# Two experts' weight blocks interleaved in a new order, and six raw places with four low-half places instead of seven with three

## What was changed

The units of BIG and FEW are mixed: in a group of one pair the order was B B B B F F F F F F B B, and is B B B F B F F F F B F B. The rings go from seven raw and three low-half places to six and four, and VectorE splits unit j+3 where it split j+2, at the same step as ScalarE. TensorE does the turn of FEW after a1 of BIG and not after a0; both fold_in come a unit or more further behind their low_half; ScalarE's silu of FEW and second low_half, and the splits of FEW's turned product, change places accordingly.

```diff
@@ -131,9 +131,9 @@
 SPLITS = CHUNKS
 RAW = 3
 HALVES = 4
-ERAW = 7
+ERAW = 6
 EHI = 4
-ELO = 3
+ELO = 4
 
 
 def last_of_unit(unit):
@@ -515,7 +515,7 @@
         selT_ready = sem("selT_ready")
         e_raw = [sem(f"e_raw{i}") for i in range(ERAW)]
         e_hi = sem("e_hi")
-        e_full = [sem(f"e_full{i}") for i in range(3)]
+        e_full = [sem(f"e_full{i}") for i in range(ELO)]
         e_used = [sem(f"e_used{i}") for i in range(ELO)]
         gathered = sem("gathered")
         xg_high = sem("xg_high")
@@ -539,10 +539,13 @@
         UP = ("a0", "a1", "b0", "b1")
         EUNITS = []
         for g in range(EG):
-            EUNITS += [(BIG, g, u) for u in UP]
+            EUNITS += [(BIG, g, "a0"), (BIG, g, "a1"), (BIG, g, "b0")]
             if g >= 1:
-                EUNITS += [(FEW, g - 1, "d0"), (FEW, g - 1, "d1")]
-            EUNITS += [(FEW, g, u) for u in UP] + [(BIG, g, "d0"), (BIG, g, "d1")]
+                EUNITS.append((FEW, g - 1, "d0"))
+            EUNITS.append((BIG, g, "b1"))
+            if g >= 1:
+                EUNITS.append((FEW, g - 1, "d1"))
+            EUNITS += [(FEW, g, "a0"), (FEW, g, "a1"), (FEW, g, "b0"), (BIG, g, "d0"), (FEW, g, "b1"), (BIG, g, "d1")]
         EUNITS += [(FEW, EG - 1, "d0"), (FEW, EG - 1, "d1")]
         PAIRS = EXPERTS // 2
         NEU = len(EUNITS)
@@ -1218,12 +1221,14 @@
 
                     for g in range(EG):
                         up(BIG, g, "a0")
+                        up(BIG, g, "a1")
                         if g >= 1:
                             turn(FEW, g - 1)
-                        for part in UP[1:]:
-                            up(BIG, g, part)
+                        up(BIG, g, "b0")
                         if g >= 1:
                             down(FEW, g - 1, "d0")
+                        up(BIG, g, "b1")
+                        if g >= 1:
                             down(FEW, g - 1, "d1")
                         else:
                             with pe.If(pair > 0):
@@ -1237,16 +1242,16 @@
                         turn(BIG, g)
                         up(FEW, g, "a1")
                         up(FEW, g, "b0")
-                        fold_in(g, 0)
-                        up(FEW, g, "b1")
                         if g == EG - 1:
                             with pe.If(pair < PAIRS - 1):
                                 pe.wait_ge(e_gtl, it * G2 + G2 - 1 + BEGUN)
                                 gather_big(0, 2 * pair)
                                 gather_big(1, 2 * pair)
                         down(BIG, g, "d0")
+                        fold_in(g, 0)
+                        up(FEW, g, "b1")
+                        down(BIG, g, "d1")
                         fold_in(g, 1)
-                        down(BIG, g, "d1")
                     with pe.If(pair < PAIRS - 1):
                         pe.wait_ge(xg_ready, 3 * it + 5)
                     turn(FEW, EG - 1)
@@ -1591,10 +1596,10 @@
                             with act.If(pair < PAIRS - 1):
                                 split(it + 1, j + 3 - NEU)
                         if kind == BIG:
-                            if part == "a0" and g >= 1:
-                                turned_high(FEW, g - 1)
                             if part == "a1":
                                 silu(BIG, g)
+                                if g >= 1:
+                                    turned_high(FEW, g - 1)
                             if part == "b1" and g == 0:
                                 with act.If(pair < 1):
                                     high_of_few(it)
@@ -1604,10 +1609,10 @@
                                         act.copy(selT[:, to:to + 2, :].rearrange("p e s -> p (e s)"), ps[4 + b][:]) \
                                             .then_inc(selT_ready, 1)
                             if part == "d0":
-                                low_half(g, 1)
                                 if g == EG - 1:
                                     with act.If(pair < PAIRS - 1):
                                         high_of_big(it + 1)
+                                silu(FEW, g)
                             if part == "d1" and g == EG - 1:
                                 turned_high(FEW, g)
                                 with act.If(pair < PAIRS - 1):
@@ -1618,7 +1623,7 @@
                             if part == "a1":
                                 low_half(g, 0)
                             if part == "b1":
-                                silu(FEW, g)
+                                low_half(g, 1)
                             if part == "d0" and g == EG - 1:
                                 keep_output(BIG)
                     keep_output(FEW)
@@ -2089,6 +2094,7 @@
             step(dve.tensor_copy(order_i[:], byplace[0:1, 5, :]))
             TS(npass_i[:], rt[0:1, 128:129], 1.0, None, ALU.add).then_inc(npass_ready, 1)
             split(0, 1)
+            split(0, 2)
             dve.wait_ge(npass_ready, 1)
             npass = dve.value_load(npass_i[0:1, 0:1], min_val=1, max_val=2)
             dve.sem_clear(vec_order)
@@ -2124,8 +2130,8 @@
                         ins.then_inc(x_added, 1)
 
                 with dve.If(p > 0):
-                    split(p * PAIRS, 0)
-                    split(p * PAIRS, 1)
+                    for first in range(3):
+                        split(p * PAIRS, first)
                 with dve.Fori(0, PAIRS) as pair:
                     it = p * PAIRS + pair
 
@@ -2156,13 +2162,13 @@
                         dve.tensor_copy(ysb[:, kind, 512:1024], ps[5 + 2 * kind][:]).then_inc(y_kept, 1)
 
                     for j, (kind, g, part) in enumerate(EUNITS):
-                        if j + 2 < NEU:
-                            split(it, j + 2)
+                        if j + 3 < NEU:
+                            split(it, j + 3)
                         else:
                             with dve.If(pair < PAIRS - 1):
-                                split(it + 1, j + 2 - NEU)
+                                split(it + 1, j + 3 - NEU)
                         if kind == BIG:
-                            if part == "a0" and g >= 1:
+                            if part == "a1" and g >= 1:
                                 turned_low(FEW, g - 1)
                             if part == "b1":
                                 gated(BIG, g)
```

## The computation

```python
def _swiglu(h, w1, w3, w2):
    return (jax.nn.silu(h @ w1) * (h @ w3)) @ w2

def _moe(h, router_w, router_b, w1, w3, w2):        # w1, w3: 8 x 1024 x 3584, w2: 8 x 3584 x 1024
    ...
    top_val, top_idx = lax.top_k(logits, TOP_K)     # 2 of 8 experts for each token
    ...
    for e in range(N_EXPERTS):
        out = out + combine[:, e:e + 1] * _swiglu(tok, w1[e], w3[e], w2[e])
```

## Baseline

| | before |
|---|---|
| time, median of 3 runs | 1899.53 us (1895.08 to 1899.73) |
| the profiled execution | 1897.86 us, span 1896.1 us |
| TensorE / VectorE / ScalarE busy | 93% / 80% / 61% |
| loads of expert weights | 336 of 1024.0 KB, 10.4 to 10.5 us from issue to landing |
| low half of one unit on VectorE | 2283 ns x192, 2284 ns x144 |
| high half of one unit on ScalarE | 1912 ns x192, 1907 ns x144 |
| GB/s in the last 20 of 40 equal slices | 392 392 397 397 379 318 395 397 397 371 320 397 397 397 371 336 396 397 398 122 |

### Profiler output for the unedited kernel

How to read it: one execution, slowest core, us unless ns; L and a number is a source line. 1 busy time by engine, 2 the same in 40 slices (tenths; PEclk the granted TensorE clock), 3 DMA queues, 4 the chain that set the end, 5 groups by cost and what they waited for, 6 DMA issues and landing times.

```text
span 1896.1 us, 28894 instructions
## 1 busy us (share of the span) xinstructions
PE 1765.5 (93%) x10380; PEld 1529.3 (81%) x10380; DVE 1525.4 (80%) x1310; ACT 1147.6 (61%) x1153; POOL 504.5 (27%) x367
## 2 busy tenths in 40 slices
PE   7989998899998989998699999999999999999997
PEld 6978998799998779988677777777777777777776
DVE  6677984698855887857589997899988999889986
ACT  3364443344443544434378887788877888778874
POOL 0785881178604876822000000000000000000000
PEclk6899999999997999999799999999999999999999
DMA  9454553458754545542399999899998999999993
GB/s 315 158 191 146 189 195 128 156 191 276 246 161 138 182 161 171 185 154 90 112 392 392 397 397 379 318 395 397 397 371 320 397 397 397 371 336 396 397 398 122
DMA packets 256496, 517.29 MB, mean 273 GB/s; under 512 B 16005, under 2 KB 111055, under 8 KB 241999
## 3 DMA queue, kind: packets, MB, share of 16 engines
q1 hardware_dynamic: 244814, 473.22, 68.8%
q0 software_dynamic: 11520, 41.95, 6.3%
HBM read 514.09 MB, written 1.05 MB: 272 GB/s over the span
## 4 chain that ended last, share of the span: by engine, by line
PE 62%; DVE 10%; issue 9%; ACT 7%; DMA 7%; POOL 4%; DVEq 0%; POOLq 0%; ACTq 0%; SPq 0%
PE ps L693 46%; ACT ehi L1520 4%; DMA raw<-in_moe_w 3%; DMA raw_more<-in_moe_w 3%; DVE elo L2024 3%; PE ps L685 2%; PE ps L686 2%; PE ps L1132 1%; POOL ada_raw L2235 1%; POOL ada_raw L2237 1%; DVE slo L394 1%; ACT hl L1571 1%; PE ps L1190 1%; PE ps L763 1%; PE ps L950 1%
## 5 line engine op out<-in xcount | busy, mean ns | idle before, releaser
L394 DVE TENSOR_TENSOR slo<-raw,shi 128x1024 fp32r<-128x1024 f32 (+2 forms) x210 | 374.2, 1821 | 84.2 <-ACT shi L385 83.1
L2024 DVE TENSOR_TENSOR elo<-raw_more,ehi 128x2048 fp32r<-128x2048 f32 x192 | 432.1, 2283 | 6.7 <-PE ps L693 6.6
L1520 ACT CAST ehi<-raw_more 128x2048 fp32r<-128x2048 f32 x192 | 364.5, 1912 | 50.4 <-PE ps L693 46.2
L693 PE MATMUL ps<-hh,shi 128*128 128x256 f32 x1280 | 372.2, 291 | 14.3 <-DVE hl L1696 13.4
L693 PE MATMUL ps<-hl,shi 128*128 128x256 f32 x1280 | 364.9, 285 | 0.0
L693 PE MATMUL ps<-hh,slo 128*128 128x256 f32 x1280 | 364.7, 285 | 0.0
L2024 DVE TENSOR_TENSOR elo<-raw,ehi 128x2048 fp32r<-128x2048 f32 x144 | 324.6, 2284 | 14.4 <-PE ps L693 6.0
L1520 ACT CAST ehi<-raw 128x2048 fp32r<-128x2048 f32 x144 | 272.4, 1907 | 43.5 <-PE ps L693 33.3
L385 ACT CAST shi<-raw 128x1024 fp32r<-128x1024 f32 (+2 forms) x210 | 208.9, 1032 | 113.8 <-PE ps L693 98.3
L693 PEld LDWEIGHTS ps<-hh,shi 128*128 128x128 f32 x1280 | 249.2, 195 | 24.0 <-issue 20.4
L693 PEld LDWEIGHTS ps<-hl,shi 128*128 128x128 f32 x1280 | 249.5, 195 | 0.3
(11 more groups left out here) (327 smaller groups left out, 3078.6 us busy)
## 6 DMA issues: line engine op xcount, KB each, us to landing
raw_more<-in_moe_w SPq DMA_DIRECT2D x192, 1024.0 KB, 10.5
raw<-in_moe_w SPq DMA_DIRECT2D x144, 1024.0 KB, 10.4
raw<-in_w_in SPq DMA_DIRECT2D x50, 1024.0 KB, 5.1
ada_raw<-in_ada_w POOLq DMA_DIRECT2D x80, 512.0 KB, 4.2
raw<-in_ffn_w SPq DMA_DIRECT2D x33, 1024.0 KB, 5.4
raw<-in_w_branch SPq DMA_DIRECT2D x8, 1024.0 KB, 5.2
raw<-in_w_out SPq DMA_DIRECT2D x8, 1024.0 KB, 5.3
raw<-in_ada_w SPq DMA_DIRECT2D x4, 1024.0 KB, 10.2
```

Of the source, the lines that this page charges most:

```text
L394: dve.tensor_tensor(slo[:, u, 0:n], raw[:, slot, half * n:(half + 1) * n], shi[:, u, 0:n].bitcast(f32), ALU.subtract).then_inc(split_full[ ...
L693: ins = mm(outp, lhs, rhs, start=first and n == 0, stop=last and n == 2, skip_group_check=True)
L1520: act.copy(ehi[:, j % EHI, :], raw_at(j % ERAW)).then_inc(e_hi, 1)
L2024: TT(elo[:, j % ELO, :], raw_at(j % ERAW), ehi[:, j % EHI, :].bitcast(f32), ALU.subtract) \
```

## Forecast, written ahead of the run

The prediction took loads to set the pace inside a pair, with nothing gained in the groups. Savings of 2 to 3 us at each of three boundaries, about 7 us off 1899.5 us, gave 1892.5 us, range 1875 to 1905.

## Measured

The edit hardly moved the run time (+0.45%).

The kernel after takes 1904.11 us (median of 20 runs, 1895.08 to 1920.98), the kernel before 1895.95 us (median of 20 runs, 1885.64 to 1905.14): ratio 1.0045, 95% interval 1.0025 to 1.0064. It is slower by about 8 us. The two profiled executions have nearly the same span (1896.1 and 1896.5 us), because the part ahead of the experts varies from run to run (in the eight profiled executions VectorE's first low half starts between 915.4 and 931.0 us); so I compare the stage of the experts, from the start of VectorE's first low half to the end of the span.

What follows compares the result with a forecast made beforehand.

Steps and rivals of the forecast that it cites:

- inside a pair the loads set the pace: Inside a pair, loading a group of twelve units takes about 31.7 us, with VectorE close behind at about 29.9 us.
- The saving that was said to be hidden: TensorE's fold waits inside groups: up to 2 us a group, 56 us over 28 groups, mostly replaced by waits for loads.
- the order gives 2 to 3 us for each boundary: At each of three stretches between pairs, where loading falls to 308 GB/s, the change saves 2 to 3 us.
- empty raw places: Between pairs, a smoother TensorE reaches the loading dips with one or two more raw places empty, saving 2 to 3 us each.
- they come from gathers and scatters that the change leaves alone: The three loading dips between pairs, lacking about 12 us each, come from gathers and scatters that stay unchanged.
- places are freed about 2 us later: A load of unit j+9 is released once unit j-1 is used, about 2 us later than before; no cost was counted.
- an unchanged total of places: Raw and low-half places together stay nine, so a load of unit j+9 still waits for unit j-1.
- The way to the other side: Inside groups, VectorE's later gated product and turned low half cost 0.6 us in each of 28 groups: 1916 us; slower had 0.15.

## Review

### Why the prediction was wrong

The forecast was about 7 us faster (1892.5 us); measured was about 8 us slower, 1904.11 us beside 1895.95 us, ratio 1.0045 (1.0025 to 1.0064). The time lies just inside the range of 1875 to 1905 us, which was wide; the direction was wrong.

**The main cause.** VectorE, three units ahead, splits a unit only after ScalarE's copy of that same unit. In the last group of a pair FEW's gated product stands in VectorE's program behind such a split, and in the new order nothing stands on TensorE between the last fold and the transposes that need the product. Three times TensorE waits 3.23 us (0 before), its granted clock falls from 1.00 to 0.50, and the gather behind takes 6.2 to 6.9 us (3.7 before); ScalarE and VectorE, which wait for that gather, split nothing for 10 to 11 us (6 before), no raw place is freed, and the loads rest. With the product moved ahead of that one split the wait was 0.84 us, the gather 3.68 us, the stage of the experts 8.1 us shorter and the time 1896.55 us. Matmuls that no result needs, put into the wait, leave the product late but kept the clock up, and took back 4.2 us of stage (one profile; the time was 1898.89 us). The tie to ScalarE's copy is the larger part of it: in the old order, with six raw and four low-half places and VectorE three units ahead, the turn still waits 2.14 us although 2.8 us of matmuls cover it, while the new order with the old rings waits 1.21 to 1.66 us, and 3.13 us once VectorE is made to wait for that copy.

**Right: inside a pair the loads set the pace, and nothing is gained there.** Apart from the first slices of the stage, those inside the pairs have 395 to 398 GB/s before and after. The smoother TensorE only shifted the waits: from 1000 to 1850 us ScalarE waited 6 us in all for loads before and 99 us after. The saving that was said to be hidden, up to 2 us a group of waits for the fold, was itself too large: the trace of the kernel before has 13.3 us in 23 waits, 0.6 us each.

**Not settled: the order gives 2 to 3 us for each boundary.** The order alone, with the old rings, took 1890.87 us, ratio 0.9992 (0.9960 to 1.0023), and its stage was 6.3 us shorter than before, which would be 2 us for each boundary. One profile each and an interval that holds 1 do not make this a proof, and no run shows that empty raw places were the reason.

**The step that failed: "they come from gathers and scatters that the change leaves alone".** The forecast took the dips in the loads between two pairs as given, since the gathers and scatters stay as they are. The gather's instructions were left alone, but not the distance between the last fold and the turn ahead of it, nor VectorE's program in front of the product. I read the order of units inside a group and never walked it past the end of the last group, where the next group's units, which elsewhere hide the product, are missing. The three dips lacked about 44 us of loading where they had lacked 35 us.

**The step that was named and not priced: places are freed about 2 us later.** I held that an unchanged total of places made the rings equal (I wrote nine; it is ten, seven and three or six and four). In the full flow they are. At a restart they are not: a ready high half was a stock, and the first raw place is now freed 4.8 us after ScalarE goes on, 3.5 us before. The rings and the third unit of lead alone, in the old order, took 1905.33 us, 1.0073 (1.0043 to 1.0102), so the loss is theirs. With the gated product moved ahead of the split as well they still took 1900.07 us, 1.0033 (1.0002 to 1.0064), 6.0 us of stage more than before. That the later restart makes these 6 us is read from the traces and fits their size (8 us of loading time); no run isolated it.

**The way to the other side was the right kind in the wrong place.** I named a later gated product as the way to a slower kernel, but priced it as 0.6 us in each of 28 groups. Inside the groups TensorE's new waits for turned products (0.9 us at most) were hidden by the loads; the cost fell three times between pairs, 3.2 us of waiting and 2.5 to 3.3 us of slower gather, of which about half reached the end.

The Trainium skill ("TensorE: Matmul & The Clock Gate", section "What's actually happening") says that the slow clock is the default state and that activity releases it. This case's trace agrees: behind the 3.23 us wait the window reads 0.50, and with 14 matmuls that no result needs in its place 1.00.

### What to carry to other kernels

When a producer engine is sent further ahead, look at what stands behind that work in its own program: a short instruction on the critical chain must not queue behind a long one that waits for a third engine. Walk a new order past the seam of the loop, since cover that each iteration gets from the next is missing at the last one; at a seam where the loads already rest, about half of each microsecond of such a wait reached the end here, and the clock that fell behind the 3.2 us wait cost another 2.5 to 3.3 us. Two rings with the same total are equal only in full flow: after a stop, what counts is how soon the first place is freed.

### What the runs showed of the hardware that I had not expected

- A single wait of 3.23 us between dense matmuls was followed by the lower clock, and so was one of 2.14 us (gather 5.8 to 6.2 us); after 1.21 us the gather kept 3.68 us in two pairs, and after 1.66 us it took 5.77 us. Where the clock fell in front of the gather, this cost 2.1 to 3.3 us, about the length of the wait again. The length of the wait alone does not decide: in the kernel before, TensorE also waits 2.7 to 2.8 us a little behind each gather; behind the second of these waits the granted clock was 0.50 for a stretch of 2 us, behind the third it stayed at 1.00.
- Inside the pairs the slices have 392 to 399 GB/s in every kernel, with six raw places and with seven. From issue to landing a unit took 10.4 to 10.5 us before and 11.2 us after.
